# A delta mixer with the convolution's taps moved ahead of and into the solver, and its output gated and split by pairs of blocks

### Which function is being tuned?

```python
def hybrid_mixer(x, ...):
    proj = x @ w_in
    (dq, dk, dv, dz, da, dbeta, glu, c_q, c_kv, k_r, gate_logits) = split(proj)
    y_dn = deltanet_branch(dq, dk, dv, dz, da, dbeta, ...)
    y_cv = conv_branch(glu, ...)          # 31-tap causal depthwise convolution
    y_mla = mla_branch(c_q, c_kv, k_r, ...)
    gates = sigmoid(gate_logits + b_gate)
    merged = gates[0] * y_dn + gates[1] * y_cv + gates[2] * y_mla
    return merged @ w_out
```

### Which lines change?

On PE, the first 12 matmuls of s19 move from behind the head sums to ahead of the wait for the solver's last copy; they wait only for the copy before it, which frees bank 2. The wait for `evac` 25 moves from ahead of the scores to the end of `first`, behind projection 25. On DVE, two rounds of taps go ahead of the solver's first copy, and a pair of taps (tiles 0 and 1) into each of steps 1 to 4; the rounds behind the solver become 3, 2, 1 and 1 in place of 1, 1, 1 and 2. The delta output goes by pairs: the second multiplication stands ahead of the first pair's low half, the second gating behind it. `ahead(n0 + 23)` moves behind both low halves, `ahead(n0 + 26)` goes (the next one, `ahead(n0 + 27)`, takes that chunk too), and eight rounds of taps ahead of line 3049 become three. The number of taps is the same.

```diff
@@ PE, behind the solver
+                pe.wait_ge(e_copied, l * HALVES + HALVES - 1)
+                s19 = take()
+                proj_part(s19, 19, 0, range(4))
                 pe.wait_ge(e_copied, l * HALVES + HALVES)
...
                 last.then_inc(hd_stats, 1)
-                pe.wait_ge(evac, evac0 + 17)
-                s19 = take()
-                proj_part(s19, 19, 0, range(4))
                 pe.wait_ge(u_copied, l + 1)
@@ PE, ahead of attention
                 pe.wait_ge(mla_sb, l * 3 + 3)
-                pe.wait_ge(evac, evac0 + 25)
...
                 def first():
                     cols_chunk(7, x_hi, x_lo)
+                    pe.wait_ge(evac, evac0 + 25)
@@ DVE, around the solver
                 last.then_inc(tok_done, 1)
+                taps(2)
...
                 for s in range(1, LEVELS):
+                    if s < 5:
+                        taps(1, (0, 1))
                     if s + 1 < LEVELS:
...
                 ahead(n0 + 20)
-                taps(1)
+                taps(3)
                 dve.wait_ge(hd_stats, call_h(l, 1) + 1)
...
-                taps(1)
+                taps(2)
                 dve.wait_ge(s_mm, l + 1)
...
                 ahead(n0 + 21)
-                taps(2)
+                taps(1)
                 dve.wait_ge(hd_rows, call_h(l, 1) + 1)
@@ DVE, delta output
                 head_scales(call_h(l, 2), 3, 8, 1.0 / P, B_EPS)
-                ahead(n0 + 23)
                 taps(1)
                 dve.wait_ge(hd_rows, call_h(l, 2) + 1)
-                for i in range(2):
+
+                def delta_scaled(i):
                     sl = slice(2 * i, 2 * i + 2)
                     v.scalar_tensor_tensor(out=work[:, sl, :], in0=out_sb[:, sl, :], scalar=cols1[:, CB_DN:CB_DN + 1],
                                            in1=ps[:, 4 + i, :].rearrange("p (k n) -> p k n", k=2),
                                            op0=ALU.mult, op1=ALU.mult)
-                    dve.drain()
+
+                def delta_gated(i):
+                    sl = slice(2 * i, 2 * i + 2)
                     v.tensor_tensor(work[:, sl, :], work[:, sl, :], z_act[:, sl, :], ALU.mult).then_inc(y_made, 1)
-                for i in range(2):
-                    y_rest(call_y(l, i + 1), work, i)
+
+                delta_scaled(0)
+                dve.drain()
+                delta_gated(0)
+                delta_scaled(1)
+                y_rest(call_y(l, 1), work, 0)
+                dve.drain()
+                delta_gated(1)
+                y_rest(call_y(l, 2), work, 1)
+                ahead(n0 + 23)
                 ahead(n0 + 25)
-                taps(6)
-                ahead(n0 + 26)
-                taps(2)
+                taps(3)
                 chunk_done(n0 + 23)
```

### What does the profiler show before the change?

One profiled execution on the slowest core, in us unless ns is written; L12 is line 12 of the kernel. 1 busy time (PEld: TensorE's weight loads), 2 busy tenths in 40 slices (PEclk: granted clock), 3 DMA queues, 4 the chain that ended last, 5 costly groups with the idle time before them and its releaser, 6 DMA issues.

```text
span 2410.1 us, 32218 instructions
## 1 busy us (share of the span) xinstructions
PE 2333.2 (97%) x13197; PEld 2000.3 (83%) x13197; DVE 1620.1 (67%) x1805; ACT 1083.9 (45%) x1258; POOL 313.7 (13%) x421
## 2 busy tenths in 40 slices
PE   5999989999999999999999999999999999899998
PEld 4787868888888888888899889788788899898887
DVE  6998567778886765554576786645654667858544
ACT  3444554444445543344364435444344455355442
POOL 3110201101103000000003800000100007400000
PEclk9999999999999999999999899999999999999999
DMA  9996439868975566555644335556456442444653
GB/s 338 361 335 228 140 104 315 304 220 305 322 263 186 183 229 209 175 194 183 214 149 132 91 106 175 174 188 216 159 191 227 135 150 81 143 131 150 208 192 123
DMA packets 336013, 477.68 MB, mean 198 GB/s; under 512 B 23067, under 2 KB 274298, under 8 KB 335866
## 3 DMA queue, kind: packets, MB, share of 16 engines
q1 hardware_dynamic: 313050, 396.33, 50.1%
q0 software_dynamic: 22816, 79.29, 9.1%
HBM read 474.52 MB, written 1.05 MB: 197 GB/s over the span
## 4 chain that ended last, share of the span: by engine, by line
PE 72%; DVE 8%; issue 6%; POOLq 5%; ACT 3%; DVEq 2%; DMA 2%; POOL 1%; SPq 0%; ACTq 0%
PE ps L948 22%; PE ps L950 22%; PE ps L949 22%; POOLq L919 3%; DVE w_lo L2286 3%; POOLq L923 2%; PE ps L1023 1%; ACT w_hi L1812 1%; DMA raw<-in_ffn_wu_dram 1%; DVE diag L2900 1%; DVE mix_mem L2406 1%; DVE parts L2375 1%; POOL n_rstd L751 1%; DVEq L2422 1%; DVE mix_mem L2916 1%
## 5 line engine op out<-in xcount | busy, mean ns | idle before, releaser
L2286 DVE TENSOR_TENSOR w_lo<-raw,w_hi 128x2048 fp32r<-128x2048 f32 (+2 forms) x374 | 823.0, 2202 | 375.3 <-ACT w_hi L1812 366.1
L1812 ACT ACTIVATE w_hi<-raw 128x2048 fp32r<-128x2048 f32 (+2 forms) x368 | 687.1, 1867 | 476.6 <-PE ps L950 179.1
L948 PE MATMUL ps<-w_hi,x_hi 128*128 128x512 f32 x1504 | 599.7, 399 | 11.0 <-DVE x_lo L2309 6.8
L950 PE MATMUL ps<-w_hi,x_lo 128*128 128x512 f32 x1504 | 589.1, 392 | 0.0
L949 PE MATMUL ps<-w_lo,x_hi 128*128 128x512 f32 x1504 | 588.2, 391 | 0.0
L948 PEld LDWEIGHTS ps<-w_hi,x_hi 128*128 128x128 f32 x1504 | 284.1, 189 | 70.6 <-issue 8.2
L950 PEld LDWEIGHTS ps<-w_hi,x_lo 128*128 128x128 f32 x1504 | 283.8, 189 | 61.0
L949 PEld LDWEIGHTS ps<-w_lo,x_hi 128*128 128x128 f32 x1504 | 284.5, 189 | 56.8 <-issue 0.5
L948 PE MATMUL ps<-x_hi,w_hi 128*128 128x256 f32 (+1 forms) x992 | 288.7, 291 | 0.1
L950 PE MATMUL ps<-x_hi,w_lo 128*128 128x256 f32 (+1 forms) x992 | 283.8, 286 | 0.0
L949 PE MATMUL ps<-x_lo,w_hi 128*128 128x256 f32 (+1 forms) x992 | 283.4, 286 | 0.0
(11 more groups left out here) (418 smaller groups left out, 2816.3 us busy)
## 6 DMA issues: line engine op xcount, KB each, us to landing
raw<-in_w_in_dram SPq DMA_DIRECT2D x96, 512.0 KB, 4.7
raw<-in_ffn_wg_dram SPq DMA_DIRECT2D x88, 512.0 KB, 4.5
raw<-in_ffn_wu_dram SPq DMA_DIRECT2D x88, 512.0 KB, 5.7
raw<-in_ffn_w_gate_dram SPq DMA_DIRECT2D x88, 512.0 KB, 4.0
raw<-in_ffn_w_up_dram SPq DMA_DIRECT2D x88, 512.0 KB, 5.0
raw<-in_ffn_wd_dram SPq DMA_DIRECT2D x80, 512.0 KB, 5.2
raw<-in_ffn_w_down_dram SPq DMA_DIRECT2D x80, 512.0 KB, 4.2
spare<-in_w_ada_dram POOLq DMA_DIRECT2D x40, 512.0 KB, 5.8
```

The lines of the kernel that those rows point to most:

```text
L948: pe.matmul(dst, wh, vh, start=start, stop=False, skip_group_check=True)
L950: return pe.matmul(dst, wl, vh, start=False, stop=stop_, skip_group_check=True)
L1812: return f(w_hi[at.hi_slot()][:, cols], raw[at.raw_slot()][:, cols], ACT.Copy)
L2286: return v.tensor_tensor(w_lo[s][:, cols], raw[s][:, cols], w_hi[at.hi_slot()][:, cols].bitcast(F32), ALU.subtract)
```

### What were the times without the change?

| | |
|---|---|
| median of three runs | 2414.47 us |
| the profiled execution's own time | 2411.86 us |
| its span | 2410.1 us |
| PE busy | 2333.2 us (97%) |
| DVE busy | 1620.1 us (67%) |
| ACT busy | 1083.9 us (45%) |
| POOL busy | 313.7 us (13%) |
| mean granted clock of PE | 0.989 |

### Faster or slower?

New time over old: 0.9949, so faster.

The changed kernel takes 2406.84 us (median of 8 runs, 2402.75 to 2409.61). The kernel before, run beside it, took 2419.80 us (median of 8, 2413.05 to 2426.11; the three runs shown above are among them). The ratio is 0.9949, with a 95% interval of 0.9936 to 0.9963: 12.3 us less, between 9.0 and 15.5, which is 0.51% and so right on the line that the prediction drew between "same" and "faster". The profiled execution took 2406.93 us.

The account below looks back on a forecast made before the run. Time could only be won where PE (97% busy) waits or runs at its lower clock. Per layer 2.0 - 1.0 + 3.0 + 0.6 + 0.5 = 5.1, twice 10.2 us, from 2414.47 to 2404.3 us; range 2397.5 to 2411.5.

Parts of the forecast that it names:

- the line that the prediction drew between "same" and "faster": Whole kernel: faster meant over 0.5% less, under 2402.4 us, chance 0.32; within 0.5% had 0.64.
- slip of R: End of POOL's power for the delta output, put off by s19 ahead of the last copy: 1.0 us per layer, bounds 0 and 2.
- delta output, to the seventh matmul: DVE behind POOL's power: moving one conversion starts the multiplication 2.2 us earlier; pairs give 0 to -0.2; part gives 2.0 us.
- merge: DVE's merge of line 3049, with fewer taps ahead: PE's whole 3.0 us wait per layer goes, 3 us to spare.
- clock at the start of branch 0: PE after the `y_lo` wait: 0.5 us per layer back from the lower clock, bounds 1.7 back and 1.7 more lost.
- score wait: PE's wait on the gate copy, moved to the end of `first`: 0.6 us per layer taken whole, dear end 0.
- Taps in the solver: DVE's taps ahead of and inside the solver hide in its idle: nothing charged, 0.5 us as the dear end.
- Taps against POOL, the slower rival: 20 more DVE taps ahead of POOL's power each hold POOL 0.43 us: 2.5 us lost per layer, 2419.5; chance 0.05.

### Why was the prediction right?

The number itself: the forecast was 2404.3 from a kernel before of 2414.47; the eight runs beside the change put that kernel at 2419.80, and the change at 2406.84, so 12.3 us (9.0 to 15.5) stand against the 10.2 forecast. By its own terms the ends of its range are 2397.9 and 2411.3, not 2397.5 and 2411.5; the result lies inside either way.

Its terms, per layer, against the stages (a plus is time won):

| step | forecast | layer 1 | layer 2 |
|---|---|---|---|
| slip of R | -1.0 | -1.21 | -1.56 |
| delta output, to the seventh matmul | 2.0 | 1.45 | 2.20 |
| merge | 3.0 | 3.0 | 3.1 |
| clock at the start of branch 0 | 0.5 | 0.91 | 0.81 |
| line 1695 to the convolution's sums | 0 | 0.10 | 0.11 |
| score wait | 0.6 | 0.6 | 0.6 |
| clock at the convolution's sums | 0 | 1.63 | -1.43 |
| sum | 5.1 | 6.48 | 3.83 |

The clock's terms are what is left: from the seventh matmul to line 1695 the full clock takes 16.65 us (after, both layers), where before took 20.56 with the merge's wait in it.

**Taps in the solver.** Right that they hide: with s19 moved back the u matmuls begin at S + 27.09, before at 27.11 and 27.21. DVE still waits ahead of its first copy (0.71 us) and of the level (0.51). The doubled pairs show how near the limit this was.

**The slip.** Size near, cause half right. The step that failed is "1.2 us later, and with them the head sums, DVE's moment and the power on POOL", for the first layer. There the u matmuls lost their half clock and the moment came at S + 33.14, 0.70 sooner than before. POOL was late by itself: its first power, 1.15 us later than before, waited for nothing. The pairs of taps lengthen POOL's additions beside them (0.63 to 1.03 above), and without those taps it is there 1.26 us sooner. In the second layer it went as forecast: moment 0.82 later, power 0.81 later. The remaining 0.75 there arose between the two powers, where a multiplication of POOL now meets the last conversion ahead of the power, and an addition did before (timeline of POOL, second layer, after and then before):

```profile
2060.23 2.72 POOL L918 TENSOR_SCALAR silu_g<-probs,cols 128x231 f32<-128x231 f32 x1 [0.17 <-issue]
```

```profile
2062.02 2.03 POOL L922 TENSOR_TENSOR diag<-diag,silu_g 128x230 f32<-128x230 f32 x1
```

The multiplication loses 1.85 us by it and the addition 1.4; smaller stretches of the other operations make up the rest.

**Taps against POOL, the slower rival.** Refuted: 14 solver taps put POOL off by about 1 us, 0.06 to 0.09 each, not 0.43; eight more by 0.4 and 0.8, not 3.4. That price is a net one. Summed up to the first power, POOL's operations that met a tap, and no level or conversion, took 2.65 and 2.04 us longer (first and second layer) with the 14 taps than in the trace without them, 0.15 to 0.19 a tap; its other operations together took 1.4 and 1.2 us less. The Trainium skill (SBUF — State Buffer, section "SBUF: two separate sides") has a DVE operation with two SBUF inputs, as a tap and a conversion are, and a GpSimd operation that reads SBUF exclude each other for the whole instruction. For single operations the trace agrees, as with POOL's addition of 2.15 us for 0.6 beside DVE's conversion at 1373.29. Summed over all taps it would have given that rival's time, and that no trace here shows.

**Delta output.** Right: the multiplication is 2.0 and 2.1 us nearer to R (forecast 2.2). The pairs give nothing by themselves, as costed, with the second wait of 1.0 to 1.4 us inside the first block where it was placed.

**Merge.** Right. It begins at S + 73.67 (forecast near 73.4) and DVE even waits 0.45 us for PE's branch; it is done about 3 us ahead of PE. The taps left behind it are 29 in the trace, not 35; nothing hung on that.

**The new wait at the power.** Foretold as "PE then only arrives later at R, which it would otherwise wait for", without a size, and the reverse happened: PE's sums come earlier, and it waits 2.8 and 2.1 us. What the prediction missed is that the moment would come sooner and R would not, so that POOL's order alone sets R. Beyond the slip of R it costs the change nothing against before, but 3 to 4 us a layer lay there, as the moved power showed.

**The clock.** The terms at branch 0 were small and of the right sign. Those at the convolution's sums, +1.6 and -1.4, were in no step and cancelled each other. So it was luck that they did not show in the sum: without them it is 10.1. In the other terms a slip larger than forecast (1.2 and 1.6 for 1.0) was made up by a larger gain of the clock at branch 0 (0.9 and 0.8 for 0.5), and that too is luck.

### What carries over to other kernels?

When a change brings work forward, look again at every instruction of a slower engine that was placed by hand to meet it: POOL's power stood right for the kernel before (0.9996 when moved) and 3 to 4 us a layer too late after (0.9927 when moved, 0.9949 when not). Filler work fits a chain of short steps only up to its idle: one pair of taps a step was free for PE, the second cost it 2.5 us a layer. With edits of a few microseconds, measure stages from a point just ahead of them, since code that no edit touched moved that point by 12 us.

### What did the runs show of the hardware that was not expected?

POOL's operations suffer from long DVE conversions far more than from taps: 2.15 us for about 0.6, and with the power moved a POOL multiplication that else takes 0.87 took 3.46. It began beside a low half of the delta output (0.69), ran through the whole conversion behind that (2.29) and ended 0.64 us behind the conversion, beside the start of the next: one POOL operation can lose more than one DVE operation's time. The timeline of POOL in that kernel, first layer:

```profile
1385.73 3.46 POOL L918 TENSOR_SCALAR silu_g<-probs,cols 128x228 f32<-128x228 f32 x1 [0.17 <-issue]
```

The granted clock at the convolution's sums was 1.00 in some traces' layers and 0.50 to 0.62 over 4 us in others, with the same instructions and PE busy throughout: from there to the scores took 9.76 us in five of the traces' layers (the first of the changed kernel, both with the power moved, and the first with the merge late and with the pairs not interleaved), 12.82 in the second of the changed kernel, and near 11.25 in seven others. What decides it no run here shows.
